# A decoder layer on 8 cores: the RG-LRU projection and gates as plain float32 products of 64 columns, with a ring of 13 tiles

## The diff under test

- `xr(c)` and `lru_gates(c)` multiply the float32 operands themselves. Each product is made as two, of 64 output features each, into the lower and the upper 64 partitions of the PSUM bank.
- The `hi` and `lo` copies of x, of the projection weights, of the gate weights and of the convolved input are gone, with the instructions that made them and the semaphores between them.
- x is loaded once, in four DMAs, into a buffer of its own, and used there; it no longer passes through the ring.
- The ring has 13 buffers from the start. The tile of `xr(c + 1)` is loaded behind all tiles of `SLOTS[c]`, where it was loaded ahead of most of them.

The diff, cut to its core:

```diff
@@ -64,7 +64,7 @@
 NLN = len(LN_ROWS)
 
 
-RING, MORE = 7, 6
+RING, MORE = 13, 0
 SLOTS_ALL = RING + MORE
 
 
...
@@ -132,12 +132,9 @@
 
 def load_order():
 
-    order = [("xw", 0), ("xr", 0), ("xw", 1), ("xw", 2), ("xw", 3), ("xr", 1)]
-    for c, tiles in enumerate(SLOTS):
-        for i, t in enumerate(tiles):
-            order.append(t)
-            if i == (len(tiles) - 7 if c == 1 else 1) and c + 1 < KC:
-                order.append(("xr", c + 1))
+    order = [("xr", 0), ("xr", 1)]
+    for c in range(1, KC):
+        order += SLOTS[c] + [("xr", c + 1)] * (c + 1 < KC)
     return order + REST, LATER
 
 
...
@@ -184,16 +181,11 @@
         xp = sb("lru_padded", [P, RNN_K - 1 + SEQ], ctx=actx)
         la, ix, av, tv, sq = (sb(f"lru_{n}", [P, SEQ], ctx=actx) for n in ("la", "ix", "a", "tanh", "root"))
         gw = sb("lru_gates", [P, GATES], ctx=actx)
-        gw_hi, gw_lo = (sb(f"lru_gates_{n}", [P, 2 * P], F32R, actx) for n in ("hi", "lo"))
-        xc_hi, xc_lo = (sb(f"lru_conv_{n}", [P, SEQ], F32R, actx) for n in ("hi", "lo"))
         mask = sb("mask", [P, SEQ], ctx=actx)
         cst = sb("softplus", [P, 8 * KC], ctx=actx)
         cstat = sb("conf_stats", [P, 4 * OWN], ctx=actx)
         x96 = sb("x_window", [P, KC * WIN], ctx=actx)
-        w_hi = [sb(f"w_hi{i}", [P, HALF], F32R, actx) for i in range(2)]
-        w_lo = [sb(f"w_lo{i}", [P, HALF], F32R, actx) for i in range(2)]
-        x_hi = sb("x_hi", [P, KC * SEQ], F32R, actx)
-        x_lo = sb("x_lo", [P, KC * SEQ], F32R, actx)
+        x = sb("x", [P, KC * SEQ], ctx=actx)
         actx.close()
 
         bctx = ExitStack()
...
@@ -290,7 +279,7 @@
             i = turn.pop(0)
             turn.append(i)
             place[t], before[t] = i, last.get(i)
-            nth[t] = nth.get(last.get(i), 0) + (t != ("xr", 0))
+            nth[t] = nth.get(last.get(i), 0) + 1
             last[i] = t
 
         def tile(t):
...
@@ -326,35 +315,24 @@
                 def load(t):
                     old = before[t]
 
-                    if old is None:
-                        if place[t] >= RING:
-                            sp.wait_ge(xr_half, 2 * KC)
-                    elif old[0] == "xw":
-                        sp.wait_ge(x_lo_made, 2 * old[1] + 2)
-                        sp.wait_ge(x96_made, old[1] + 1)
-                    elif old[0] == "xr":
-                        sp.wait_ge(w_lo_made, 2 * old[1] + 2)
-                    else:
+                    if old is not None:
                         sp.wait_ge(tile_used.sem, tile_used.at(old))
-                    if t == ("xr", 0):
-                        for s in range(2):
-                            part = slice(s * HALF, (s + 1) * HALF)
-                            sp.dma_start(tile(t)[:, part], dram["xr"][0][:, part]).then_inc(first_w_in[s], 16)
-                        return
                     n = dram[t[0]].shape[-1]
                     sp.dma_start(tile(t)[:, 0:n], dram[t[0]][t[1]]).then_inc(loaded[place[t]], 16)
 
                 for t in order_a:
                     load(t)
+                    if t == ("xr", 0):
+                        for q in range(4):
+                            sp.dma_start(x[:, q * D:(q + 1) * D], dram["xw"][q]).then_inc(x_in[q], 16)
+                        sp.dma_start(vec[:, :], dram["vecs"]).then_inc(vec_in, 16)
                     if t == ("xr", 1):
-                        sp.dma_start(vec[:, :], dram["vecs"]).then_inc(vec_in, 16)
-                    if t == ("cg0", 0):
                         sp.dma_start(gw[:, :], dram["gates_w"][0]).then_inc(gw_in, 16)
                     if t == ("xr", 2):
                         sp.dma_start(consts[:, :], dram["consts"]).then_inc(const_in, 16)
                     if t == ("rnn", KC - 1):
 
-                        sp.wait_ge(xr_half, 2 * KC)
+                        sp.wait_ge(tile_used.sem, tile_used.at(("xr", KC - 1)))
                         sp.dma_start(mem[:, :].rearrange("p (m n) -> p m n", m=2),
                                      dram["mem"].rearrange("(m p) n -> p m n", p=P)).then_inc(mem_in, 16)
                 for t in order_b:
...
@@ -413,9 +391,9 @@
                     if q == 1:
                         pool.wait_ge(mask_row_in, 16)
                         pool.partition_broadcast(mask[:, :], tv[0:1, :], channels=P).then_inc(G.sem, G.mark("mask"))
-                    in_ring(pool, ("xw", q))
+                    pool.wait_ge(x_in[q], 16)
                     pool.tensor_copy(x96[:, q * 4 * WIN:(q + 1) * 4 * WIN].rearrange("p (k t) -> p k t", t=WIN),
-                                     tile(("xw", q))[:, :].rearrange("p (k t) -> p k t", t=SEQ)[:, :, SEQ - WIN:])\
+                                     x[:, q * D:(q + 1) * D].rearrange("p (k t) -> p k t", t=SEQ)[:, :, SEQ - WIN:])\
                         .then_inc(x96_made, 1)
 
                 rows_staged(0)
...
@@ -516,32 +494,31 @@
                                            src[:, j * P:(j + 1) * P], square[IDENT])
                     ins.then_inc(E.sem, E.mark(f"T_{name}"))
 
-                def xr(c, s):
+                def xr(c):
 
                     if c > 1:
                         pe.wait_ge(V.sem, V.at(f"xp{c - 1}"))
-                    pe.wait_ge(w_lo_made, 2 * c + s + 1)
-                    for k in range(HK):
-                        kk = s * HK + k
-                        if c == 0 and k % 2 == 0:
-                            pe.wait_ge(x_lo_made, kk // 2 + 1)
-                        wh, wl = w_hi[s][:, k * P:(k + 1) * P], w_lo[s][:, k * P:(k + 1) * P]
-                        xh, xl = x_hi[:, kk * SEQ:(kk + 1) * SEQ], x_lo[:, kk * SEQ:(kk + 1) * SEQ]
-                        pe.matmul(xr_bank(c), wh, xh, start=kk == 0, stop=False)
-                        pe.matmul(xr_bank(c), wh, xl, start=False, stop=False)
-                        ins = pe.matmul(xr_bank(c), wl, xh, start=False, stop=kk == KC - 1)
-                    ins.then_inc(xr_half, 1)
+                    t = ("xr", c)
+                    in_ring(pe, t)
+                    for k in range(KC):
+                        if c == 0 and k % 4 == 0:
+                            pe.wait_ge(x_in[k // 4], 16)
+                        for h in range(2):
+                            rows_of = slice(h * OWN, (h + 1) * OWN)
+                            ins = pe.matmul(xr_bank(c)[rows_of, :], tile(t)[:, k * P + h * OWN:k * P + (h + 1) * OWN],
+                                            x[:, k * SEQ:(k + 1) * SEQ], start=k == 0, stop=k == KC - 1)
+                    ins.then_inc(tile_used.sem, tile_used.mark(t))
 
                 def lru_gates(c):
-                    pe.wait_ge(V.sem, V.at(f"gw_lo{c}"))
-                    pe.wait_ge(V.sem, V.at(f"xc_lo{c}"))
+                    pe.wait_ge(gw_in, 16 * (c // GATE_PAIR + 1))
+                    pe.wait_ge(V.sem, V.at(f"conv{c}_{RNN_K - 1}"))
                     if c:
                         pe.wait_ge(A.sem, A.at(f"thi{c - 1}"))
                     for j in range(2):
-                        wh, wl = gw_hi[:, j * P:(j + 1) * P], gw_lo[:, j * P:(j + 1) * P]
-                        pe.matmul(psum[:, 2 + j, :], wh, xc_hi[:, :], start=True, stop=False)
-                        pe.matmul(psum[:, 2 + j, :], wh, xc_lo[:, :], start=False, stop=False)
-                        ins = pe.matmul(psum[:, 2 + j, :], wl, xc_hi[:, :], start=False, stop=True)
+                        for h in range(2):
+                            first = c % GATE_PAIR * 2 * P + j * P + h * OWN
+                            ins = pe.matmul(psum[h * OWN:(h + 1) * OWN, 2 + j, :], gw[:, first:first + OWN], xc[:, :],
+                                            start=True, stop=True)
                     ins.then_inc(E.sem, E.mark(f"gates{c}"))
 
                 def window_transposes(k):
...
@@ -570,8 +547,7 @@
 
 
                 for c in range(KC):
-                    xr(c, 0)
-                    xr(c, 1)
+                    xr(c)
                     if c == 1:
                         lru_gates(0)
                         pe.wait_ge(x96_made, 4)
...
@@ -874,16 +850,6 @@
 
             @block.scalar
             def _(act):
-                def w_his(c, s):
-                    if c == 0:
-                        act.wait_ge(first_w_in[s], 16)
-                    else:
-                        in_ring(act, ("xr", c))
-
-                        act.wait_ge(xr_half, 2 * c + s - 1)
-                    act.activation(w_hi[s][:, :], tile(("xr", c))[:, s * HALF:(s + 1) * HALF], ACT.Copy)\
-                       .then_inc(w_hi_made, 1)
-
                 def window_tanh(k):
                     act.wait_ge(V.sem, V.at(f"cg{k}"))
                     act.activation(t1[:, 0:BANK + M], t1[:, 0:BANK + M], ACT.Tanh, scale=0.5)\
...
@@ -900,15 +866,8 @@
                                        src.rearrange("p (j b t) -> p b j t", b=P // n, t=n),
                                        ACT.Copy, scale=0.5).then_inc(A.sem, A.mark(f"cwin{k}_{i}"))
 
```

(59 more changed lines are left out.)

## The program it belongs to

```python
def _rg_lru(xr, w_a, b_a, w_x, b_x, lam):
    xb = xr.reshape(bsz, seq, RNN_BLOCKS, RNN_BLOCK)          # 16 blocks of 128
    r = jax.nn.sigmoid(jnp.einsum('bshi,hij->bshj', xb, w_a).reshape(bsz, seq, D_RNN) + b_a)
    i = jax.nn.sigmoid(jnp.einsum('bshi,hij->bshj', xb, w_x).reshape(bsz, seq, D_RNN) + b_x)
    log_a = (-LRU_C * r) * jax.nn.softplus(-lam)
    ...
def _hybrid_mixer(x, w_in, b_in, ...):
    proj = x @ w_in + b_in                                     # (512, 2048) x (2048, 12288)
    xr, gr, ca, cg, g_rnn, g_conf = jnp.split(proj, IN_SPLITS, axis=-1)
    xr = _causal_dwconv(xr, rnn_conv_w, rnn_conv_b)            # 4 taps
    h = _rg_lru(xr, ...)
    y_rnn = (h * jax.nn.gelu(gr)) @ w_rnn_out
    ...
    merged = jax.nn.sigmoid(g_rnn) * y_rnn + jax.nn.sigmoid(g_conf) * y_conf
    return merged @ w_mix_out
def reference(...):
    x = _layer_norm(DN_ALPHA * x + mix, ...)
    x = _layer_norm(DN_ALPHA * x + _memory_cross_attention(x, mem, ...), ...)
    return _layer_norm(DN_ALPHA * x + _peer(x, ...), ...)      # gathers rows of peer_u and peer_v
```

## Baseline

| | before |
|---|---|
| time, median of 3 (range) | 1142.76 us (1142.2 to 1143.44) |
| profiled execution: its time, the span of its slowest core | 1141.9 us, 1140.1 us |
| mean granted TensorE clock of that core | 0.901 |
| TensorE / VectorE / ScalarE / GpSimd busy | 930.8 / 533.2 / 213.3 / 186.4 us |
| bytes moved, mean rate | 372.89 MB, 327 GB/s |

### One profiled run, no edit

The page is one execution under the profiler, slowest core; times in us unless marked ns, Lnnn a source line. Parts: engine busy times, 40 slices in busy tenths (PEclk is TensorE's granted clock), DMA queues, the critical chain, the costliest instruction groups (busy, mean ns, idle before and its releaser), DMA issues.

```text
span 1140.1 us, 11462 instructions; the slowest of 8 cores (1135.5 to 1140.1 us)
## 1 busy us (share of the span) xinstructions
PE 930.8 (82%) x4657; PEld 438.1 (38%) x4657; DVE 533.2 (47%) x920; ACT 213.3 (19%) x290; POOL 186.4 (16%) x215
## 2 busy tenths in 40 slices
PE   5999999999999997887689986455999776656664
PEld 3555445555555554332136522422443321111111
DVE  5614778879976644120011002699999760000001
ACT  4523324524334632010011001100000000000000
POOL 4102000000110004010000010322333323223310
PEclk9999999999999999789999999865555559999999
DMA  9999999999999999999999999999999999999995
GB/s 294 338 336 330 314 301 293 311 326 316 321 342 343 329 340 343 333 343 343 335 341 343 340 328 343 279 338 338 341 333 339 333 340 338 337 337 335 343 332 191
DMA packets 53653, 372.89 MB, mean 327 GB/s; under 512 B 6624, under 2 KB 6752, under 8 KB 8928
## 3 DMA queue, kind: packets, MB, share of 16 engines
q1 hardware_dynamic: 33136, 235.21, 61.8%
q0 software_dynamic: 19168, 134.32, 34.7%
q10 hardware_dynamic: 1296, 2.62, 0.7%
HBM read 370.55 MB, written 0.52 MB: 325 GB/s over the span
## 4 chain that ended last, share of the span: by engine, by line
PE 43%; DMA 36%; DVE 11%; issue 7%; ACT 2%; SPq 0%; POOL 0%; POOLq 0%; DVEq 0%; ACTq 0%
DMA ring<-d_peer_v,expert_rows 17%; PE psum L485 13%; DMA ring<-d_peer_u,expert_rows 6%; PE psum L500 5%; PE psum L530 4%; PE psum L531 4%; PE psum L532 4%; DMA ring<-d_pq 3%; DMA ring<-d_k 3%; DMA ring<-d_q 3%; PE psum L718 2%; PE psum L504 2%; DMA ring<-d_xo 2%; DVE work L1552 2%; DMA ring<-d_xw 2%
## 5 line engine op out<-in xcount | busy, mean ns | idle before, releaser
L867 PE MATMUL psum<-ring,act_spread 128*64 128x512 f32 x512 | 124.0, 606 | 71.3 <-DMA ring<-d_peer_v,expert_rows 71.3
L851 PE MATMUL psum<-x_rows,pick_row 128*128 128x512 f32 x256 | 142.6, 689 | 22.4 <-DVE work L1552 22.2
L1552 DVE SCALAR_TENSOR_TENSOR work<-ring,psum 128x1024 f32<-128x1024 f32 x128 | 148.0, 1218 | 14.7 <-DMA ring<-d_peer_u,expert_rows 13.3
L1343 DVE BATCH_NORM_STATS2 moments<-psum 128x6 f32<-128x512 f32 x3 | 2.1, 699 | 242.6 <-PE psum L867 196.3
L530 PE MATMUL psum<-x_hi,w_hi 128*128 128x512 f32 x256 | 102.9, 402 | 13.1 <-DVE w_lo L1111 12.2
L485 PE MATMUL psum<-ring,work 128*64 128x512 f32 x384 | 91.9, 621 | 21.1 <-DMA ring<-d_xo 10.4
L851 PEld LDWEIGHTS psum<-x_rows,pick_row 128*128 128x128 f32 x256 | 62.9, 303 | 101.0 <-DVE work L1552 99.4
L531 PE MATMUL psum<-x_lo,w_hi 128*128 128x512 f32 x256 | 100.6, 393 | 0.0
L532 PE MATMUL psum<-x_hi,w_lo 128*128 128x512 f32 x256 | 100.4, 392 | 0.0
L867 PEld LDWEIGHTS psum<-ring,act_spread 128*64 128x64 f32 x512 | 31.6, 137 | 164.4 <-DMA ring<-d_peer_v,expert_rows 119.2
L473 POOL DMA_INDIRECT ring<-d_peer_u,expert_rows x64 | 60.5, 946 | 158.2 <-DVE work L1552 94.8
(11 more groups left out here) (257 smaller groups left out, 1038.1 us busy)
## 6 DMA issues: line engine op xcount, KB each, us to landing
ring<-d_cg SPq DMA_DIRECT2D x16, 1024.0 KB, 15.0
ring<-d_ca SPq DMA_DIRECT2D x16, 1024.0 KB, 13.2
ring<-d_gr SPq DMA_DIRECT2D x16, 1024.0 KB, 10.6
ring<-d_grnn SPq DMA_DIRECT2D x16, 1024.0 KB, 13.4
ring<-d_gconf SPq DMA_DIRECT2D x16, 1024.0 KB, 10.6
ring<-d_rnn SPq DMA_DIRECT2D x16, 1024.0 KB, 16.5
ring<-d_cfo SPq DMA_DIRECT2D x16, 1024.0 KB, 13.5
ring<-d_mix SPq DMA_DIRECT2D x16, 1024.0 KB, 28.4
```

The costliest lines, as they stand in the source:

```text
L851: ins = pe.matmul(psum[:, 2 + 2 * (i % 3) + b, :], pick[:, t * QUAD:(t + PARTS) * QUAD], x_rows[:, k * HALF + b * BANK:k * HALF + (b + 1) ...
L867: ins = pe.matmul(psum[k * OWN:(k + 1) * OWN, b, :], spread[:, n * OWN:(n + 1) * OWN], ring[g % SLOTS_ALL][:, k * HALF + b * BANK:k * HALF ...
L1552: dve.scalar_tensor_tensor(junk[k][:, :], ring[t % SLOTS_ALL][:, k * HALF:(k + 1) * HALF], 1.0, pair(1 + i % 3), ALU.mult, ALU.mult, accum ...
```

## Expected

The prediction took TensorE to bound the kernel up to about 437 us and transfers later (470 to 630 us). Projection stage +47 us, longer ring -9 us, sum +38 us: 1180 us, range 1167 to 1191.

## Timing with the edit

The kernel now needs 3.1% more time.

The changed kernel takes 1179.57 us (median) where the kernel before takes 1142.76 us: ratio 1.0308, 95% interval 1.0269 to 1.0347. The profiled spans are 1177.2 us after and 1140.1 us before, 37.1 us apart.

What follows compares the result with a forecast made beforehand.

Steps and rivals of the forecast that it cites:

- The main cause: Mixer projection on TensorE: a chunk goes from 48 records to 64 records of 0.22 us, +3.0 us, +48 us in 16 chunks.
- The rival of the prediction: Projection: two 64-column products overlap, a pair costs 0.44 us, a chunk 7 us, time about 1120 us; faster given 4%.
- The step that the projection stage ends 47 us later: Mixer: projection chunks +48 us and gates +3 us, less 2 us at the start and 2 us in the last gate chain.
- the earlier start: Start of the kernel: without splitting x and weights on ScalarE and VectorE, perhaps 2 us come back.
- the rest of the stage: Mixer outside the projection chunks: gates from 6 records to 8, +3 us in all, less 2 us at the start.
- from the end of the last projection to the first `mix` product: End of the mixer: without the splitting, the last gate chain returns 2 us.
- The step that the longer ring gives back 9 us: First mix product: about 10 tiles ahead before, 13 with the new ring full; 3 tiles of 3.1 us, 9 us back.

## Afterwards

### Why the prediction was right in direction and size, and where two of its steps missed

**The main cause, and it was named rightly.** The mixer is bound by TensorE, and the plain float32 projection gives TensorE more to do: a chunk of 128 features takes 64 records in 13.73 us, where the three float32r products took 48 records in 11.1 us. For all 16 chunks that is 40.1 us (2.6 to 2.8 us for each of the last 14, 2.9 us for the first two together). The control: with three of 16 input groups left out, so that a chunk took 11.16 us as before, and everything else as changed, the kernel took 1147.33 us, 0.9934 (0.9893 to 0.9974) of the kernel before in the same group of runs, against 1.0308 and, repeated, 1.0283 with all 16. Without the added records nothing of the loss is left. A second cause works only together with them: the loader stands still at the load of `mem`, which adds 13.6 us of the loss with all 16 groups and nothing measurable with 13.

What a product costs can be read from the two traces: 128 output features times 512 positions cost three times 0.23 us in the split form and four times 0.2146 us in plain float32 (two products of 64 columns, two records each). The Trainium skill, "FP8 and Floating Point Precision", section "TensorE Precision Notes", says that true FP32 takes 4 passes through the array; the trace agrees in size, as one plain float32 product of all 128 columns took 0.871 us (13.93 / 16), 3.8 times the 0.23 us of a float32r product, though it leaves two records and not four. Dropping the work of VectorE and ScalarE (68.0 and 53.7 us of busy time less) was no gain: TensorE was busy for 56.55 of 57.00 us in the middle of the mixer before, and hardly waited for either.

**The rival of the prediction did not come about.** It said that a pair of 64-column products might cost 0.44 us in place of 0.88; measured is 0.858 us. It could be ruled out from the trace before the change, where 12 such products for the other tiles, already in pairs on the lower and upper half, showed as 24 records in 5.3 us, 0.88 us a pair.

**The step that the projection stage ends 47 us later was too large: it was 32.6 us** (first `mix` product at 468.4 us before and 501.0 us after). Three terms were off. A record was put at 0.22 us, from a group of 24 that held the join to its neighbours; over 64 records in a row it is 0.2146 us. This makes 0.35 us a chunk, and the first two chunks, where the records of before were slower at the start, grew by 2.9 us and not by 6: together the projection's miss, 40.1 us measured where 48 us were forecast. Between the projections a chunk became slightly shorter, although the gates have two records more: the tiles and joins around them, 12.32 us for seven tiles before, are 12.02 us after, and with the earlier start (0.75 us, not 2) the rest of the stage came out 2.4 us shorter where 1 us longer was forecast. And from the end of the last projection to the first `mix` product the time fell from 32.9 to 27.8 us, 5.1 us where 2 us were forecast: before, the gates of the last chunk waited 2.59 us for the split operand and their six products then ran in 2.8 us, in a stretch with a granted clock of 0.83 on average; after, the wait is 1.36 us and the eight records take 1.7 us at 1.00. That is 2.4 us. The other 2.7 us lie behind the gates, where the clock before was down as well (0.50 on average from 460 to 470 us): the last eight records of the `rnn` products took 3.1 us before and 1.9 us after. How much of the 5.1 us is clock and how much the change, no run separates.

**The step that the longer ring gives back 9 us failed.** It held that by the first `mix` product about 10 tiles would be ahead before and 13, a full ring, after. In the traces 5 `mix` tiles had landed by then before and 4 after, and in all the changed kernel had moved 1.4 MB less. In fact the loader stood still for 23.7 us at the load of `mem`, which waits for the last projection, and no `mix` tile had been asked for when that projection ended; the DMA engines carried nothing from 460 to 470 us. Instead of 9 us coming back, another 4.5 us were lost between the first `mix` product (+32.6 us) and the end (+37.1 us), about what 1.4 MB take at 341 GB/s. With the load of `mem` moved behind the fifth `mix` tile the kernel stood at 1.0165 of the kernel before and the changed kernel beside it at 1.0283, 13.6 us more; 9 `mix` tiles had then landed by the first `mix` product. The 13.6 us are the prediction's miss (-9 against +4.5 is 13.5 us), so the return that it priced needed a loader that does not stop. That it would then come from the longer ring is not shown: no run has the later load with 7 buffers. With the ring of before (7 buffers and 6 more later) and nothing else different, the changed kernel stood at 1.0267 (1.0219 to 1.0314) of the kernel before, against 1.0283 (1.0266 to 1.0300) with 13, and its loader was one tile behind at the end of the last projection: in the kernel as changed the longer ring is worth 3 us, one tile, or less.

**So the sum was right by luck, by two misses that cancel.** Forecast +47 - 9 = +38 us; measured +32.6 + 4.5 = +37.1 us in the profiled spans. The forecast of 1180 us owes its closeness to that. Either miss alone would have put the time just outside the range of 1167 to 1191 us: 14 us lower, 1166 us, or 13.5 us higher, 1194 us.

What stays open: why float32r records of 128 columns are 0.23 us apart and the plain ones of 64 columns 0.2146 us. Plain float32 with weight loads of 128 columns took 13.93 us a chunk in place of 13.73 us, so the width of the weight load (a mean of 190 ns for 128 columns, 138 ns for 64) has a small part in it; what the type adds, no run separates.

### What to carry to other kernels

Before a split float32r product is replaced by a plain float32 one, count passes: three against four for the same features, which is a loss wherever TensorE bounds, however much work VectorE and ScalarE are spared. When loads run ahead in one queue, look for any load in it that waits for something late: here a longer ring only brought the loader to that wait sooner, and the buffers behind it stayed empty. Price a record from a long run of the same kind, not from a short group with its joins.

### What the runs showed of the hardware

- Two plain float32 products of 64 columns, into the lower and the upper half of the partitions, take together 0.858 us, about what one of 128 columns takes (0.871 us, from 13.93 us for 16, both at full clock), as if the halves ran side by side. What one product of 64 columns costs alone, no run shows.
- The time of the same kernel went with the clock that was granted under eight busy cores (the groups of runs were on different chips, so chip and clock are not separated): the kernel with the later load of `mem` took 1.0354 of the kernel before where the clock in the mixer was about 0.88 on the slowest core, and 1.0165 where it was 1.00. The kernel before itself took 1183.3 us in that group and 1155.1 us in the other. Stretches with a clock near 0.81 showed a chunk of 17.0 us in the kernel with 128 columns, where such a chunk took 14.4 us at 0.96 and 13.9 us at 1.00. The Trainium skill, "TensorE: Matmul & The Clock Gate", section "Part 1: The HAM clock gate", says that a die with three or more cores in dense matmuls is held at 13/16 of the clock. The 0.81 of those stretches is that level, but from 60 to 200 us only two of the eight cores had it, the others 0.88 to 0.91 on average, and in the profiled executions of the other groups all eight cores kept 1.00 through the mixer; the measurements decide.
